# A four-layer decoder trunk in three super tiles: block 0 in a place of its own

### Which function is being tuned?

```python
def _mixer_inputs(x, p):
    xn = _rmsnorm(x, p["norm_w"])
    h = jnp.einsum("btd,de->bte", xn, p["w_in"])
    q, k, v, z_a, gate_b, gate_c, h_b, z_b, u, v_c, z_c, g = _split_cols(h)
    ...
    conv_in = gate_c * h_b
    gates = jax.nn.sigmoid(g + p["b_gate"]).reshape(n, t, N_BRANCHES, D_MODEL)

def _merge(x, y_a, y_b, y_c, z_a, z_b, z_c, gates, p):
    a = jnp.einsum("bte,ed->btd", jax.nn.silu(z_a) * y_a, p["w_out_a"])
    b = jnp.einsum("bte,ed->btd", jax.nn.silu(z_b) * y_b, p["w_out_b"])
    c = jnp.einsum("bte,ed->btd", jax.nn.silu(z_c) * y_c, p["w_out_c"])
    m = gates[:, :, 0] * a + gates[:, :, 1] * b + gates[:, :, 2] * c
    return x + jnp.einsum("btd,de->bte", m, p["w_o"])

for l in range(DEPTH):                       # 4 layers, prompt and sample
    q, k, v, z_a, gate_b, conv_in, z_b, u, v_c, z_c, gates = _mixer_inputs(yp, p)
    y_a = _attn_prompt(q, k, v, sinks[l])    # window of 128: this block and the one before
    conv_out, conv_last = _causal_conv(zeros, conv_in, conv_w[l])
    y_c = _spatial_gate(u, v_c, w_spatial[l], b_spatial[l])   # chunks of 128
    yp = _merge(yp, y_a, gate_b * conv_out, y_c, z_a, z_b, z_c, gates, p)
    ...                                      # the same for the sample
```

### What does the change do?

Block 0, which only layer 0 reads and only for its k and v, gets 128 columns of its own ahead of the others in the normalised input, and its raw input lies in a buffer that is otherwise used late in a layer. The first super tile's seven columns then hold blocks 1 to 7, the second 8 to 14, the third 15 to 19 and S. In the last layer of the first super tile the four blocks 4 to 7 are worked as two tiles of two blocks. The input of the second super tile's first tile is loaded into its own home during layer 0. The norms of the start are put at other places in the order.

```diff
 STS = [
-    [[0, 1, 2, 3], [4, 5, 6]],
-    [[7, 8, 9, 10], [11, 12, 13]],
-    [[14, 15, 16, 17], [18, 19, "S"]],
+    [[1, 2, 3], [4, 5, 6, 7]],
+    [[8, 9, 10, 11], [12, 13, 14]],
+    [[15, 16, 17], [18, 19, "S"]],
 ]
+HALO = 128
...
+HALO_TILE = Tile(2, -HALO, [0])
...
+        if (si, l) == (0, 0):
+            out[0].insert(0, HALO_TILE)
+        if (si, l) == (0, L - 1):
+            wide = out[1][-1]
+            halves = [Tile(1, wide.c0, wide.blocks[:2]), Tile(2, wide.c0 + 256, wide.blocks[2:], 1)]
+            out = [lst[:-1] + halves for lst in out]
         return out
...
-    for tl in tiles_of(0):
+    for tl in [HALO_TILE] + tiles_of(0):
         for c in range(NCH):
             do("load", Item(si=0, tl=tl, c=c, after=None))
+    for c in range(NCH):
+        do("load_home", Item(si=1, tl=tiles_of(1)[0], c=c, home="X", after=("v", (0, 0, 1)) if c == 0 else None))
     do("bias", Item(si=0, sample=False))
     for tl in tiles_at(0, 0)[0]:
-        squares, sums, factor, products = norm_steps(0, 0, tl)
-        if tl.t == 0:
+        squares, sums, factor, products = norm_steps(0, 0, tl, "M" if tl is HALO_TILE else None)
+        if tl is HALO_TILE:
...
             tag = ("xn", tl.t)
+            lag = 2 if tl.t == 0 else 3
             for c in range(NCH):
-                weave.after(1 + c // 2, squares[c], tag)
-                weave.after(2 + c // 2, sums[c], tag)
-            weave.after(6, factor, tag)
+                weave.after(lag + c // 2 * tl.t, squares[c], tag)
+                weave.after(lag + c // 2 * tl.t + tl.t, sums[c], tag)
+            weave.after(lag + 5 * tl.t, factor, tag)
             for c in range(NCH):
-                weave.after(6 + c // 4, products[c], tag)
+                weave.after(lag + (5 + c // 4) * tl.t, products[c], tag)
...
             if turning:
-                homes = {tl.t: "AB" if tl.t == 1 else "X" for tl in full}
                 load_home(si + 1, tiles_of(si + 1)[1], "AB", None)
-                for tl in full:
-                    if tl.t not in [tk.t for tk in tiles]:
-                        for c in range(NCH):
-                            load_next(tl, c, ("xn", (si, l, tl.t, NCH - 1)))
-                        follow(si + 1, 0, tiles_of(si + 1)[tl.t], lambda c: 1 + c // 2)
-                        homes[tl.t] = None
-                    elif homes[tl.t] == "X":
-                        follow(si + 1, 0, tiles_of(si + 1)[tl.t], lambda c: 1 + c // 2, "X")
-                    else:
-                        late = max(8 * len(tiles) - 7, 6)
-                        follow(si + 1, 0, tiles_of(si + 1)[tl.t], lambda c: late + c // 2, "AB")
+                late = max(8 * len(tiles) - 7, 6)
+                follow(si + 1, 0, tiles_of(si + 1)[0], lambda c: 1 + c // 2, "X")
+                follow(si + 1, 0, tiles_of(si + 1)[1], lambda c: late + c // 2, "AB")
             for tl in tiles:
                 if not at_end:
                     for tn in tiles_at(si, l + 1)[0]:
-                        if tn.t == tl.t:
-                            follow(si, l + 1, tn, lambda c: c + 1)
+                        if tn.was == tl.t:
+                            follow(si, l + 1, tn, (lambda c: c + 1) if tn.t < 2 else (lambda c: 7 + c // 2))
...
-                    q.wait_ge(*at("x_in0_5", 0))
+                    q.wait_ge(*at("x_in0_3", 0))
```

More of the change, by code:

```diff
@@ L77, with was @@
     blocks: list
+    before: int = None
+    @property
+    def was(self):
+        return self.t if self.before is None else self.before
     @property
@@ L85, in cols, with xcols @@
         return slice(self.c0, self.c0 + self.n)
+    @property
+    def xcols(self):
+        return slice(HALO + self.c0, HALO + self.c0 + self.n)
     @property
@@ L576, in order_of_work @@
             now["gates"] = it["psg"]
[L579 to L583, removed]
             def load_home(sn, tn, home, after):
@@ L638, in order_of_work @@
             if turning:
-                for tl in tiles:
+                for tn in tiles_of(si + 1):
                     for ec in range(8):
-                        owed.append(Item(si=si + 1, tl=tiles_of(si + 1)[tl.t], c=ec, after=("res", (si, l, tl.t, ec))))
+                        owed.append(Item(si=si + 1, tl=tn, c=ec, after=("res", (si, l, tiles[-1].t, ec))))
     weave.all()
@@ L656 @@
                + ["x_in%d_%d" % (t, c) for t in range(2) for c in range(NCH)]
-               + ["xh_in%d_%d" % (t, c) for t in range(2) for c in range(NCH)]
+               + ["xh_in%d_%d" % (t, c) for t in range(3) for c in range(NCH)]
                + ["y_out%d" % i for i in range(NTMP)]
@@ L731, in program @@
         xT = sb("xT", [128, NCH, STW], F32)
-        xnT = sb("xnT", [128, NCH, STW], BF16)
+        xnT = sb("xnT", [128, NCH, HALO + STW], BF16)
         PAB = sb("PAB", [128, 2 * 4 * STW], BF16)
@@ L750, in program @@
         BTS = [sb("bt%d" % i, [128, 512], BF16) for i in range(NBT)]
-        NEGH = sb("NEGH", [128, 64], F32)
+        NEGH = sb("NEGH", [128, 1], F32)
         SMALL = [sb("sm%d" % i, [128, 256], F32) for i in range(2)]
@@ L754, in program @@
         HOME = {"X": XH[:].rearrange("p (c n) -> p c n", c=NCH),
+                "M": MBR[:].bitcast(F32)[:, 0:NCH * HALO].rearrange("p (c n) -> p c n", c=NCH),
                 "AB": PAB[:].bitcast(F32)[:, 0:NCH * 384].rearrange("p (c n) -> p c n", c=NCH)}
@@ L849, in project @@
             def project(out, w, c0, nc_, tl, last, xn=None):
-                cols = tl if isinstance(tl, slice) else tl.cols
+                cols = tl if isinstance(tl, slice) else tl.xcols
                 for k in range(NCH):
@@ L865, in _ @@
                     q.wait_ge(*at("xsq", (it["si"], it["l"], tl.t, c)))
-                    mm = pe.matmul(PSB[pst.index][:, 0:tl.n], ONESB[:], xnT[:, c, tl.cols], start=(c == 0), stop=(c == NCH - 1))
+                    mm = pe.matmul(PSB[pst.index][:, 0:tl.n], ONESB[:], xnT[:, c, tl.xcols], start=(c == 0), stop=(c == NCH - 1))
                     if c == NCH - 1:
@@ L891, in _ @@
                         for k in range(NCH):
-                            mm = pe.matmul(PSB[ps.index][:, b * 128:(b + 1) * 128], xnT[:, k, bc:bc + 128], w[:, k, 128:256],
+                            mm = pe.matmul(PSB[ps.index][:, b * 128:(b + 1) * 128], xnT[:, k, HALO + bc:HALO + bc + 128], w[:, k, 128:256],
                                            start=(k == 0), stop=(k == NCH - 1))
@@ L912, in _ @@
                         if it["slot"] == 0 and h == 0:
-                            q.wait_ge(*at("prev_k", (si, l)))
+                            q.wait_ge(*(at("prev_k", (si, l)) if si > 0 else at("qk", (0, 0, HALO_TILE.t, "k"))))
                         for kv in range(2):
@@ L943, in _ @@
                         if slot == 0:
-                            q.wait_ge(*at("prev_v", (si, l)))
+                            q.wait_ge(*(at("prev_v", (si, l)) if si > 0 else at("v", (0, 0, HALO_TILE.t))))
                         for g in range(4):
@@ L956, in _ @@
                     for k in range(NCH):
-                        mm = pe.matmul(PSB[ps.index][:], xnT[:, k, bc:bc + 128], w[:, k, :], start=(k == 0), stop=(k == NCH - 1))
+                        mm = pe.matmul(PSB[ps.index][:], xnT[:, k, HALO + bc:HALO + bc + 128], w[:, k, :], start=(k == 0), stop=(k == NCH - 1))
                     mm.then_inc(up("ps", ps), 1)
@@ L979, in _ @@
                     e = it["before"]
-                    project(PSB[it[name].index][:, 0:e + tl.n], W(it["w"]), i * 128, 128, slice(tl.c0 - e, tl.c0 + tl.n), it[name])
+                    project(PSB[it[name].index][:, 0:e + tl.n], W(it["w"]), i * 128, 128, slice(HALO + tl.c0 - e, HALO + tl.c0 + tl.n), it[name])
                 elif what == "b_gb":
@@ L1061, in _ @@
                     else:
-                        q.wait_ge(*at("res", (si, l - 1, tl.t, c)))
+                        q.wait_ge(*at("res", (si, l - 1, tl.was, c)))
                     if (si, l) > (0, 0):
                         q.wait_ge(*at("ps", it["gates"]))
-                    act.activation(xnT[:, c, tl.cols], x_at(it), AF.Square).then_inc(up("xsq", (si, l, tl.t, c)), 1)
+                    act.activation(xnT[:, c, tl.xcols], x_at(it), AF.Square).then_inc(up("xsq", (si, l, tl.t, c)), 1)
                 elif what == "norm_factor":
@@ L1200, in _ @@
                     else:
-                        q.wait_ge(*at("res", (si, l - 1, tl.t, c)))
-                    dve.scalar_tensor_tensor(xnT[:, c, tl.cols], x_at(it), NW[:, l * 8 + c:l * 8 + c + 1], PSB[pst.index][:, 0:tl.n],
+                        q.wait_ge(*at("res", (si, l - 1, tl.was, c)))
+                    dve.scalar_tensor_tensor(xnT[:, c, tl.xcols], x_at(it), NW[:, l * 8 + c:l * 8 + c + 1], PSB[pst.index][:, 0:tl.n],
                                              op0=ALU.mult, op1=ALU.mult).then_inc(up("xn", (si, l, tl.t, c)), 1)
@@ L1369, in _ @@
                     else:
-                        q.wait_ge(*at("res", (si, l - 1, tl.t, ec)))
```

(8 more changed lines are left out.)

### Where does the old version spend its time?

One profiled execution on the slowest core, in us unless ns is written; L12 is line 12 of the kernel. 1 busy time (PEld: TensorE's weight loads), 2 busy tenths in 40 slices (PEclk: granted clock), 3 DMA queues, 4 the chain that ended last, 5 costly groups with the idle time before them and its releaser, 6 DMA issues.

```text
span 2988.8 us, 56221 instructions; the slowest of 8 cores (2980.6 to 2988.8 us)
## 1 busy us (share of the span) xinstructions
PE 2879.4 (96%) x18308; PEld 1574.1 (53%) x18308; DVE 1305.0 (44%) x2691; ACT 1156.9 (39%) x2198; POOL 1227.9 (41%) x1298
## 2 busy tenths in 40 slices
PE   6999999998799999999999999999999999999999
PEld 3566676655355555555555555555555555555554
DVE  3524525444353255235424532662364246425633
ACT  4335335342352254236324523532352254226321
POOL 2542643424164326425431733444264327333542
PEclk9999999999899999999999999999999999999999
DMA  9555656869957444634644444954454463535442
GB/s 179 107 99 92 114 104 112 148 123 153 207 106 145 81 81 75 122 70 89 117 83 82 78 82 88 214 123 80 73 94 96 83 102 64 108 71 98 82 93 64
DMA packets 76137, 312.70 MB, mean 105 GB/s; under 512 B 17616, under 2 KB 32976, under 8 KB 46544
## 3 DMA queue, kind: packets, MB, share of 16 engines
q0 software_dynamic: 45024, 263.34, 49.7%
q1 hardware_dynamic: 30832, 45.76, 5.2%
HBM read 561.11 MB, written 19.15 MB: 194 GB/s over the span
## 4 chain that ended last, share of the span: by engine, by line
PE 89%; ACT 3%; issue 2%; DMA 2%; DVE 2%; POOL 1%; SPq 0%; ACTq 0%; DVEq 0%; POOLq 0%
PE ps L855 54%; PE ps L1025 13%; PE ps L1038 8%; PE ps L993 4%; PE ps L957 4%; PE ps L916 1%; PE ps L947 1%; PE ps L866 1%; PE ps L892 1%; DMA WMT<-wspt 1%; DMA xT<-xp 1%; PE ps L1004 1%; PE ps L940 1%; ACT tmp L1052 0%; PE ps L881 0%
## 5 line engine op out<-in xcount | busy, mean ns | idle before, releaser
L855 PE MATMUL ps<-xnT,ring 128*128 128x384 bf16 (+5 forms) x9888 | 1882.8, 337 | 38.3 <-DVE MBR L1353 12.7
L855 PEld LDWEIGHTS ps<-xnT,ring 128*128 128x128 bf16 x9888 | 926.2, 98 | 808.7 <-issue 106.8
L1361 DVE SCALAR_TENSOR_TENSOR tmp<-tmp,ps 128x384 f32<-128x384 f32 (+3 forms) x552 | 321.4, 583 | 839.0 <-ACT tmp L1170 570.2
L1170 ACT ACTIVATE tmp<-ps,BGH 128x384 f32<-128x384 f32 (+3 forms) x552 | 334.3, 606 | 826.1 <-PE ps L855 814.7
L1499 POOL TENSOR_TENSOR tmp<-tmp 128x384 f32<-128x384 f32 (+3 forms) x184 | 193.1, 1049 | 521.7 <-DVE tmp L1361 521.6
L1441 POOL TENSOR_TENSOR bt<-PAB,BIAS 128x512 bf16<-128x512 f32 x288 | 358.3, 1269 | 81.5 <-ACT PAB L1113 80.8
L1387 POOL DMA_DIRECT2D ring<-wp x240 | 135.8, 566 | 622.8 <-PE ps L1038 253.2
L1025 PE MATMUL ps<-PAB,ring 128*128 128x384 bf16 (+3 forms) x1472 | 316.4, 337 | 1.8 <-DVE tmp L1188 1.4
L1038 PE MATMUL ps<-MBR,ring 128*128 128x384 bf16 (+3 forms) x1472 | 281.9, 341 | 2.7 <-POOL MBR L1499 2.7
L1499 POOL TENSOR_TENSOR MBR<-tmp 128x384 bf16<-128x384 f32 (+3 forms) x184 | 194.1, 1055 | 199.8 <-DVE tmp L1361 197.7
L1052 ACT ACTIVATE tmp<-ps 128x512 f32<-128x512 f32 (+3 forms) x200 | 99.5, 498 | 336.0 <-PE ps L855 329.4
(11 more groups left out here) (111 smaller groups left out, 2267.1 us busy)
## 6 DMA issues: line engine op xcount, KB each, us to landing
ring<-wp POOLq DMA_DIRECT2D x132, 1024.0 KB, 8.7
ring<-wp POOLq DMA_DIRECT2D x96, 1152.0 KB, 9.0
xT<-xp SPq DMA_DIRECT2D x24, 256.0 KB, 10.1
ring<-wp POOLq DMA_DIRECT2D x12, 512.0 KB, 5.2
yp<-tmp SPq DMA_DIRECT2D x16, 256.0 KB, 3.9
sko<-ck SPq DMA_DIRECT2D x4, 960.0 KB, 16.9
svo<-cv SPq DMA_DIRECT2D x4, 960.0 KB, 21.7
xT<-xp SPq DMA_DIRECT2D x16, 192.0 KB, 16.9
```

The lines of the kernel that those rows point to most:

```text
L855: mm = pe.matmul(out, w[:, k, c0:c0 + nc_], xnT[:, k, cols], start=(k == 0), stop=(k == NCH - 1))
L1170: act.activation(TMPS[tg.index][:, 0:tl.n], PSB[psg.index][:, 0:tl.n], AF.Tanh, bias=BGH[:, bcol:bcol + 1], scale=0.5).then_inc(up("tgh", ...
L1361: dve.scalar_tensor_tensor(tg[:, 0:n], tg[:, 0:n], 1.0, PSB[it["psa"].index][:, 0:n], op0=ALU.add, op1=ALU.mult).then_inc(up("tg", key), 1)
```

### What were the times without the change?

| what | value |
|---|---|
| median of three runs | 2996.31 us |
| the profiled execution's own time | 2990.39 us |
| its span, slowest core (core 7) | 2988.8 us |
| spans of the eight cores | 2980.6 to 2988.8 us |
| TensorE busy | 2879.4 us, 96% |
| VectorE, ScalarE, GpSimd busy | 44%, 39%, 41% |
| chain that ended last: TensorE | 89% |
| DMA, mean over the span | 105 GB/s |

### Did it help?

Run time stayed within half a per cent, up by 0.49%.

The changed kernel takes 3008.14 us (median; the kernel before 2998.65 us on the same chip). The ratio is 1.0049, with a 95% interval of 1.0038 to 1.0059, so it is slower by about 15 us, where 22 us less were forecast. The ratio leaves disturbed runs out, the medians don't.

A forecast was written before the change was run, and what follows sets the result against it. TensorE was taken to set the time, busy 96% of the span, its steady work moved and not reduced. Terms 18 + 5 - 2 + 4 - 6 gave 19 us, plus 3 us from the clock: 2996 - 22 = 2974 us, range 2958 to 2989.

The forecast's parts named there:

- three places of the first super tile: TensorE's idle time that counts: the turn to the second super tile, the last layer there, and the start.
- The start: Before the q projections: both large tiles' norms stand behind the halo's k projection, one after the other, about 6 us more.
- The first turn: From first to second super tile: the next tile is loaded hundreds of microseconds earlier, 18 us back of about 22 lost.
- The last layer's u projections: First super tile's last layer: two tiles instead of one take away 5 us of the 6.0 us wait for VectorE's products.
- The 2 us to be given back by narrower steps: First super tile's last layer: narrower steps leave ScalarE's fixed costs less covered, about 2 us lost.
- The layers between: Earlier layers of the first super tile: the wider second tile should hide about 4 us more.
- The 3 us for a better clock at fewer pauses: Whole kernel: fewer pauses give a little more from the clock, 3 us on top of the 19 us sum.
- The prediction's other way: Second tile's load lands 20 us after the gates, 14 us output work waits, start loses 12 us: about 3000 us.
- the late second tile: At the first turn, in the slower outcome: its load lands 20 us after the gates, and shorter output work waits.

### Why was the prediction wrong?

The forecast was 22 us less, 2974 us. The kernel became about 15 us slower, 3008 us. The step that failed is that all idle time that counts lies at three places of the first super tile: the third super tile, which gives up a block, was put at nothing, and it was not asked what its shorter layer would run into. It ran into a wait that costs the slowest core about 21 us, and the cores 16 us in the mean.

**The main cause.** The sample block's attention in the first layer of the third super tile waits for its two bias tables, whose loads SyncE issues behind 24 residual loads. GpSimd multiplies them into the scores, and TensorE's output matmuls wait for that. Before, the second table landed from 3.4 us ahead of GpSimd's use of it to 0.65 us too late, depending on the core, and TensorE waited for it on none. The change gives that super tile six blocks in place of seven. On the mean of the cores the scores come 7.0 us sooner after the first residual load, the last table is issued 3.8 us later, and it lands 2.8 us longer after its issue; it lands 15.5 us behind the scores, for 2.0 us before. TensorE waits 8.8 to 15.4 us on every core, and on the slowest loses about 7 us more at half clock. With the two table loads moved ahead of the residual loads, that wait was gone on all cores, the mean of the core spans fell from 3001.1 to 2985.2 us and the ratio to the kernel before from 1.0049 to 1.0019. The same move made in the kernel before changed nothing (1.0002). What makes the tables' issue and landing later was not isolated; the transfers are at the limit there in both kernels, with a DMA share of 1.0 to 1.1.

The clock's part in this reads as follows. After a stretch without a matmul from 2092 to 2104 us the granted clock was 0.50 of full speed, the 1.2 GHz level, from 2106 to 2120 us on core 0. The Trainium skill's page "TensorE: Matmul & The Clock Gate", section "Part 1: The HAM clock gate (the "warmup" mystery)", has two levels, 1.2 and 2.4 GHz, and idling brings the lower one. The trace agrees: eight 384-column matmuls took 2.74 us there and 1.46 us at full clock.

**The start** was forecast 6 us worse, and is about 10 us worse by the trace: the first layer's first z_a projection begins at 129.1 us for 108.1, 21.0 us later, of which the block more is about 11, by the next layer (73.8 for 62.5 us from first k to first z_a). The mechanism, the two wide norms one after the other behind the halo's k, was right, the size was not: the wide tile's squares run from 37.22 to 44.02 us, where before the second tile's ran from 27.43 to 33.51, and its products and k only follow them. With the norms in the old order, q began at 43.4 to 47.1 us on seven cores, where it began at 54.8 to 56.6 us with the change, the mean span fell by 11.3 us, and the ratio was 1.0032; the eighth core was still held up by its input. The clock is not what grew there: it was at 0.50 during the wide tile's k matmuls (47 to 52 us), and in the kernel before as well during the second tile's (36.1 to 40.1 us).

**The first turn** was forecast 18 us better, and brought 13: it takes 26.6 us for 35.8, with some 3.5 us more of output matmuls (16 groups at 0.87 us for 8 at 1.30). What is missing from the 18 us is of the size of a wait that the sum did not have: TensorE stands 4.5 us behind VectorE, which waits for output stores to free its buffers, 2.7 to 6.9 us over the cores. The early load of the first tile was named as the reason for the gain, but it is only part of it: made alone in the kernel before, it brought 3 us, ratio 0.9989, as the second tile's load then held the turn up for 14.2 us of TensorE's waits. In the changed kernel that load lands a median of 11.4 us after its issue, for 29.3 us in that run, under longer output work; how the rest of the gain divides between the two is not shown.

**The last layer's u projections** were forecast 5 us better: their waits fell from 6.0 to 1.1 us. That term was right. The 2 us to be given back by narrower steps do not show: all of TensorE's waits from that layer's first k to its first output matmul fell from 13.1 to 7.4 us. The first layer of the second super tile took 3.7 us less as well, which was not forecast (79.6 for 83.4 us from its first k to its first z_a).

**The layers between** were forecast 4 us better, and are 4 us worse. The third layer's stretch from its first k to its first z_a projection grew by 15.5 us (72.2 for 56.7) where the second layer's grew by 11.3 for the same one block. Its waits for ScalarE, VectorE and GpSimd rose from 5.5 to 9.1 us, and in its later part the granted clock was 0.96 for 0.99. No run isolated it. The 3 us for a better clock at fewer pauses did not come either: the mean granted clock of the slowest core went from 0.992 to 0.989.

**The sum.** On the slowest cores, about 10 at the start, 4 in the third layer and 21 at the tables (from first k to first z_a 93.4 us for 84.9, where the next layer, with a block less too, takes 10.6 us less, 74.8 for 85.4; and 2 in z_a) against 13, 5 and 4 at the turn, in the u projections and behind the turn: 13 us slower, where the profiled executions differ by 14.8 (3005.15 and 2990.39). With the tables and the start both mended the kernel took 2985.19 us, a ratio of 0.9974, with an interval of 0.9955 to 0.9994: the gain that was forecast is there in kind, 8 us of it (2 to 13), and two costs of the change hide it.

The prediction's other way, about 3000 us, came near the measured time partly by luck: the start did lose 10 of its 12 us, but the late second tile that was to cost the rest held TensorE up for only 1.9 us at the turn, and the third super tile was not in it.

### What carries over to other kernels?

A change that shortens one stage brings forward every deadline in it: before moving work, list the transfers that are issued inside the stage with how long before their use they land, and look at those with little to spare. In the kernel before, the last table landed between 3.4 us ahead of its use and 0.65 us behind it. TensorE's waits do not show this, since none of its cores waited, and one core alone shows only its own margin. Where the slowest of eight cores sets the time, the mean of the core spans also shows better than the ratio what each cost is worth: the two moves brought 15.9 and 11.3 us by it, and 26.1 us together.

### What did the runs show of the hardware that was not expected?

Issuing a transfer from SyncE can take long: the issue of the first table took 11.66 us on core 0, where it took 0.89 us before (core 7) and 0.40 us when moved ahead. On four of the eight cores it took 4.06 to 12.94 us, on the other four 0.38 to 0.77 us. It lies in a stretch in which the DMA engines were full (share 1.02 to 1.11 from 2040 to 2092 us), and one of the residual loads ahead of it took 14.97 us to issue. That the full engines hold the issue up is not shown: with the tables moved ahead the share was 1.04 around their issue (2020 to 2060 us). The Trainium skill's page "DMA: Bandwidth & Descriptors", section "Issuing engines are not separate DMA queues", calls the sequencer's time for starting a transfer usually small beside the transfer. Here the issue takes 11.66 of the 16.8 us from its start to the landing, and the measurement decides. The same section says that transfers of all engines share the 16 DMA engines. The trace agrees: with weights, which GpSimd issues, and residuals, which SyncE issues, under way beside it, at a share of 1.03, the 512 KB table took these 16.8 us to land, and 5.3 us before, at a share of 0.75. Which transfer slowed which was not isolated.

An early load of one tile also made another late: with the first tile's load gone from the turn of the kernel before, the second tile's pieces, issued from 764.89 us on, were still coming at 796 us. They landed a median of 29.3 us after their issue (28.6 to 29.6 over the cores), for 17.2 to 18.5 us with that load in its old place, at a DMA share of 1.02 over that turn for 0.95. What took its place in the transfers was not isolated.
